# Tanh gates among the SiLUs, a later first group for the second half, and the gated product side by side in DRAM

## The diff under test

The sigmoids of the two merge gates become `tanh(x/2)`; VectorE forms `(tanh + 1) * y` and the factor 0.5 moves into the residual add behind w_out. The order of the merge changes on all engines, the SiLUs of the convolution are issued in parts among the gates, and the second half's norm is spread over several steps. The product a lies in SBUF and in DRAM with 4 channel groups side by side as the last index, one store per half and unit of 4 chunks (4 before) and one load per stack (4 before); channels are put in an order that fits this in the weights. The halo's product is stored in two parts. Halo temporaries get a ring of 4. At the start the load of the second half waits for the statistics of the first, and its root and norm come earlier.

```diff
+def merge_steps(p):
+    a, b = 2 * p, 2 * p + 1
+    steps = [(a, 0, "b"), (a, 0, "a"), (b, 0, "b"), (a, 1, "b"), (a, 1, "a"), (b, 0, "a"), (b, 1, "b"), (b, 1, "a")]
+    return steps + [(n, i, w) for i in (2, 3) for n in (a, b) for w in "ba"]
+
+def shifted(rows):
+    return bass.AP(tensor=rows.tensor, offset=rows.offset, ap=[[4, 4]] + [list(a) for a in rows.ap])
...
-    a_d = nc.dram_tensor("a", [DC, P, HALO + NH * TT], BF16, kind="Internal").ap()
+    a_d = nc.dram_tensor("a", [2, P, HALO + NH * TT, 4], BF16, kind="Internal").ap()
...
-    stack = sregb[:, 0:NSTACK * 4 * SCOLS].rearrange("p (r g n) -> p r g n", g=4, n=SCOLS)
+    stack = sregb[:, 0:NSTACK * 4 * SCOLS].rearrange("p (r n g) -> p r n g", g=4, n=SCOLS)
...
                                 m = pe.matmul(psum[b][32 * g:32 * g + 32, :], wc[:, 4 * cc + g, q, :],
-                                              stack[:, r % NSTACK, g, 4 * q:4 * q + TT], q == 0, q == 7)
+                                              stack[:, r % NSTACK, 4 * q:4 * q + TT, g], q == 0, q == 7)
...
         def pe_merge(p):
-            for i in range(4):
-                wb, wa = take(p, ("gb", i)), take(p, ("ga", i))
-                for n in halves(p):
+            wb, wa = {}, {}
+            for n, i, w in merge_steps(p):
+                cs = (2 * i, 2 * i + 1)
+                if w == "b":
...
         def act_start():
...
             act.activation(sq_H, h_H, AF.Square).then_inc(act_step, ("H", "ffn1", "sq", 7))
+            act_root(1, "ffn1")
+            act_root("H", "ffn1")
...
-            if p == 0:
-                act.wait_ge(dve_step, ("H", "mix", "mask"))
-                act.dma_start(a_d[:, :, 0:HALO].rearrange("c p n -> p c n"), a_H).then_inc(landed["ah"], 0)
...
+        def act_store_a(n, u):
+            if n == "H":
+                act.wait_ge(dve_step, ("H", "mix", "mask", u))
+                act.dma_start(a_d[u, :, 0:HALO, :], a_H[:, u]).then_inc(landed["ah%d" % u], 0)
+            else:
+                act.wait_ge(dve_step, (n, "mix", "a", 4 * u + 3))
+                act.dma_start(a_d[u, :, HALO + n * TT:HALO + (n + 1) * TT, :], am[:, n % 2, u]).then_inc(a_out[n % 2][u], (n, u))
...
-            for j in range(4):
-                act.dma_start(stack[32 * j:32 * j + 32, r % NSTACK, :, :],
-                              a_d[c, :, n * TT + 1 + j:n * TT + 1 + j + SCOLS].rearrange("(g p) t -> p g t", p=32)).then_inc(stack_in[r % NSTACK], (n, c, j))
+            rows = a_d[u, 32 * b:32 * b + 32, n * TT + 1:n * TT + 1 + SCOLS, :].rearrange("p t g -> p (t g)")
+            act.dma_start(stack[:, r % NSTACK], shifted(rows)).then_inc(stack_in[r % NSTACK], (n, c))
...
+        def act_gate(n, ps_name, label, bias, c):
+            act.wait_ge(dve_step, ("c", "halfb"))
+            out = gate_ring(n, label, c).open(act, (n, "mix", label, c), dve_step, (n, "mix", "merged", c))
+            out = gate_of(n, label, c, out)
+            act.wait_ge(group, (n, "mix", ps_name, c))
+            act.activation(out, ps_of(n, "mix", ps_name, c), AF.Tanh, bias=halfb[:, bias + c:bias + c + 1], scale=0.5).then_inc(
+                act_step, (n, "mix", label, c))
 
         def act_merge(p):
...
+            a, b = 2 * p, 2 * p + 1
+            for n, i, w in merge_steps(p):
+                c = 2 * i
+                if (n, i, w) == (a, 0, "b"):
+                    act_conv_out(a, (0, 1, 2, 3))
+                    act_gate(a, "gb", "gbs", 8, 0)
+                    act_conv_mean(b)
+                    act_conv_out(a, (4, 5))
+                    act_gate(a, "gb", "gbs", 8, 1)
+                    act_conv_out(a, (6, 7))
+                    act_conv_root(b)
+                    act_warm(AF.Silu)
+                elif w == "b":
+                    act_gate(n, "gb", "gbs", 8, c)
+                    act_gate(n, "gb", "gbs", 8, c + 1)
+                else:
+                    act_gate(n, "ga", "gas", 0, c)
+                    act_gate(n, "ga", "gas", 0, c + 1)
+                if (n, i, w) == (b, 0, "b"):
+                    act_conv_out(b, (0, 1, 2, 3))
...
+                if (n, i, w) == (a, 1, "b"):
+                    act_conv_out(b, (4, 5))
+                if (n, i, w) == (a, 1, "a"):
+                    act_conv_out(b, (6, 7))
...
+        def dve_gated(n, c, gate, branch, label):
+            t = gate_of(n, gate, c)
+            dve.wait_ge(act_step, (n, "mix", gate, c))
+            dve.wait_ge(group, (n, "mix", branch, c))
+            dve.scalar_tensor_tensor(t, t, 1.0, psum[bank[n, "mix", branch, c]][:, :], ALU.add, ALU.mult).then_inc(dve_step, (n, "mix", label, c))
...
+            if what == "mix":
+                dve.scalar_tensor_tensor(h, psum[bank[n, what, "o", c]][:, :], 0.5, h, ALU.mult, ALU.add).then_inc(dve_step, (n, what, "h", c))
...
             sp_load_h(0)
-            sp.wait_ge(slot_cast[0], 0)
+            sp.wait_ge(group, (0, "ffn1", ("sum", 6)))
             sp_load_h(1)
```

More of the change, by code:

```diff
@@ L31 @@
 NSTACK = 4
+NTMPH = 4
 LATE = ()
@@ L242, in build_program @@
     warm = sb("warm", [P, 2], F32)
+    halfb = sb("halfb", [P, 16], F32)
     sqb = sb("sqb", [P, TT], BF16)
+    tmpH = sb("tmpH", [P, NTMPH, HALO], F32)
     tmpf = sb("tmpf", [P, NTMP, TT], F32)
@@ L293, in build_program @@
     tmpb = tmpf[:, :, :].bitcast(BF16)
-    tmp_H = big[:, 12256:12288]
-    banks, tmps, sqs = Ring(NBANK), Ring(NTMP), Ring(NSQ)
+    banks, tmps, sqs, tmpHs = Ring(NBANK), Ring(NTMP), Ring(NSQ), Ring(NTMPH)
     roots = [Ring(1), Ring(1)]
@@ L334, in build_program @@
     xs_in = count("xs_in", 16)
-    a_out = [count("a_out%d" % i, 16) for i in range(16)]
+    a_out = [[count("a_out%d_%d" % (h, u), 16) for u in range(2)] for h in range(2)]
     stack_in = [count("stack_in%d" % i, 16) for i in range(NSTACK)]
-    landed = {k: count("landed_" + k, 16) for k in ("vecs", "vb", "prep", "xh", "mem", "ah")}
+    landed = {k: count("landed_" + k, 16) for k in ("vecs", "vb", "prep", "xh", "mem", "ah0", "ah1")}
     before = {}
@@ L350, in build_program, with gate_ring, gate_of @@
     slot_freed = {}
+    def gate_ring(n, label, c):
+        return sqs if n % 2 == 1 and label == "gbs" and c < 2 else tmps
+    def gate_of(n, label, c, i=None):
+        ring = gate_ring(n, label, c)
+        i = ring.at[n, "mix", label, c] if i is None else i
+        return (sqf if ring is sqs else tmpf)[:, i, :]
     def direct(n, what):
@@ L520, in pe_conv_stat @@
             else:
-                b = psum[banks.open(pe, (n, "conv", "csum"), dve_step, (n, "conv", "mrstd"))]
+                b = psum[banks.open(pe, (n, "conv", "csum"), act_step, (n, "conv", "mu"))]
             pe.wait_ge(pool_step, (n, "conv", "csum", 7))
@@ L558, in pe_merge @@
         def pe_merge(p):
-            for i in range(4):
-                wb, wa = take(p, ("gb", i)), take(p, ("ga", i))
-                for n in halves(p):
-                    for cc in range(2):
-                        c = 2 * i + cc
+            wb, wa = {}, {}
+            for n, i, w in merge_steps(p):
+                cs = (2 * i, 2 * i + 1)
+                if w == "b":
+                    if n == 2 * p:
+                        wb[i] = take(p, ("gb", i))
+                    for cc, c in enumerate(cs):
                         b = banks.open(pe, (n, "mix", "yb", c), dve_step, (n, "mix", "t2", c))
-                        pe_group(b, TT, (n, "mix", "yb", c), DC, lambda k: wb[:, k, cc * P:(cc + 1) * P], lambda k: vm[:, n % 2, k, :],
+                        pe_group(b, TT, (n, "mix", "yb", c), DC, lambda k: wb[i][:, k, cc * P:(cc + 1) * P], lambda k: vm[:, n % 2, k, :],
                                  lambda k: (dve_step, (n, "mix", "m", k)))
@@ L568, in pe_merge @@
                         b = banks.open(pe, (n, "mix", "gb", c), act_step, (n, "mix", "gbs", c))
-                        pe_group(b, TT, (n, "mix", "gb", c), DC, lambda k: wb[:, k, 256 + cc * P:256 + (cc + 1) * P],
+                        pe_group(b, TT, (n, "mix", "gb", c), DC, lambda k: wb[i][:, k, 256 + cc * P:256 + (cc + 1) * P],
                                  lambda k: xn_of(n)[:, k, :], None, late)
-                    for cc in range(2):
-                        c = 2 * i + cc
+                    if n == 2 * p + 1:
+                        drop(p, ("gb", i), (n, "mix", "gb", 2 * i + 1))
+                else:
+                    if n == 2 * p:
+                        wa[i] = take(p, ("ga", i))
+                    for cc, c in enumerate(cs):
                         b = banks.open(pe, (n, "mix", "ga", c), act_step, (n, "mix", "gas", c))
-                        pe_group(b, TT, (n, "mix", "ga", c), DC, lambda k: wa[:, k, 256 + cc * P:256 + (cc + 1) * P],
+                        pe_group(b, TT, (n, "mix", "ga", c), DC, lambda k: wa[i][:, k, 256 + cc * P:256 + (cc + 1) * P],
                                  lambda k: xn_of(n)[:, k, :])
-                    for cc in range(2):
-                        c = 2 * i + cc
```

(146 more changed lines are left out.)

55 lines of the change are left out of this document (28 added, 27 removed).

## What the kernel has to compute

```python
def conformer_conv_branch(a_val, a_gate, conv_w, conv_b, ln_g, ln_b, w_a_out):
    a = a_val * jax.nn.sigmoid(a_gate)
    a = causal_depthwise_conv(a, conv_w, conv_b)          # width 31
    a = jax.nn.silu(layer_norm(a, ln_g, ln_b))
    return a @ w_a_out

def reference(...):
    h = x
    h = h + 0.5 * swiglu(rms_norm(h, ffn1_norm), ffn1_w_gu, ffn1_w_down)
    n = rms_norm(h, mix_norm)
    p = n @ w_in + b_in
    a_val, a_gate, b_u, b_v, g_a, g_b = jnp.split(p, split_at, axis=-1)
    y_a = conformer_conv_branch(a_val, a_gate, ...)
    y_b = spatial_gating_branch(b_u, b_v, ...)            # gelu, layer norm, 128x128 causal mix
    merged = jax.nn.sigmoid(g_a) * y_a + jax.nn.sigmoid(g_b) * y_b
    h = h + merged @ w_out
    h = h + memory_cross_attention(rms_norm(h, xattn_norm), rms_norm(mem, mem_norm), w_q, w_kv, w_o)
    h = h + 0.5 * swiglu(rms_norm(h, ffn2_norm), ffn2_w_gu, ffn2_w_down)
    return rms_norm(h, final_norm)
```

## Where the time went without the edit

| | |
|---|---|
| time, median of 3 runs | 3401.96 us (3400.08 to 3404.28) |
| profiled execution, its own time | 3421.33 us |
| its span (slowest core, core 3) | 3419.8 us; all cores 3386.5 to 3419.8 us |
| mean granted TensorE clock | 0.980 on core 3, 0.990 at most (core 5) |
| TensorE busy | 3316.8 us, 97% |
| VectorE busy | 1188.8 us, 35% |
| ScalarE busy | 1076.6 us, 31%, of it 117 table loads, 150.1 us |
| GpSimd busy | 534.7 us, 16% |
| stack loads (DRAM a to SBUF) | 256 issues of 135.0 KB, 5.4 us to landing |

### Profiler output for the unedited kernel

How to read it: one execution, slowest core, us unless ns; L and a number is a source line. 1 busy time by engine, 2 the same in 40 slices (tenths; PEclk the granted TensorE clock), 3 DMA queues, 4 the chain that set the end, 5 groups by cost and what they waited for, 6 DMA issues and landing times.

```text
span 3419.8 us, 48422 instructions; the slowest of 8 cores (3386.5 to 3419.8 us)
## 1 busy us (share of the span) xinstructions
PE 3316.8 (97%) x17631; PEld 1508.6 (44%) x17631; DVE 1188.8 (35%) x1902; ACT 1076.6 (31%) x1796; POOL 534.7 (16%) x471
## 2 busy tenths in 40 slices
PE   7999889999999999999999999999999999899998
PEld 2444335444444443444444444444444444344443
DVE  2113443542332245353142135535233224535322
ACT  3112363342121236253221124535312113625211
POOL 0002040222100204031120012112211010403101
PEclk8899899999999999999999999999999999999999
DMA  9547877576661244223243137222236124522211
GB/s 208 145 98 177 187 170 151 125 193 148 185 197 55 100 129 124 77 72 124 88 161 124 59 117 174 84 76 92 97 115 191 60 88 131 134 74 75 75 60 70
DMA packets 104231, 411.17 MB, mean 120 GB/s; under 512 B 12480, under 2 KB 53696, under 8 KB 72384
## 3 DMA queue, kind: packets, MB, share of 16 engines
q1 hardware_dynamic: 47376, 300.25, 25.1%
q0 software_dynamic: 9504, 63.97, 11.5%
q10 hardware_dynamic: 47120, 43.86, 5.9%
HBM read 386.99 MB, written 85.00 MB: 138 GB/s over the span
## 4 chain that ended last, share of the span: by engine, by line
PE 86%; DVE 4%; issue 3%; ACT 3%; DMA 2%; ACTq 1%; DVEq 0%; POOL 0%; POOLq 0%; SPq 0%
PE ps L86 85%; DVE sb_big L95 2%; ACTq L124 1%; ACT L92 1%; DVE sb_xnT L98 1%; DMA sb_sreg<-a 1%; ACT sb_tmpf L92 1%; DMA a<-sb_big 0%; DMA sb_hT<-x 0%; ACT root L92 0%; PE ps L89 0%; ACT sb_big L92 0%; DVE sb_bst L115 0%; DMA sb_wslots<-w 0%; PE root L86 0%
## 5 line engine op out<-in xcount | busy, mean ns | idle before, releaser
L86 PE MATMUL ps<-sb_xnT,sb_wslots 128*128 128x512 bf16 x8192 | 1840.3, 385 | 45.3 <-DVE sb_tmpf L95 24.7
L86 PEld LDWEIGHTS ps<-sb_xnT,sb_wslots 128*128 128x128 bf16 x8192 | 806.5, 99 | 1029.8 <-issue 149.9
L86 PE MATMUL ps<-sb_big,sb_wslots 128*128 128x512 bf16 (+1 forms) x5520 | 1087.4, 355 | 6.1 <-DVE sb_big L98 3.2
L86 PEld LDWEIGHTS ps<-sb_big,sb_wslots 128*128 128x128 bf16 x5520 | 493.3, 98 | 577.9 <-issue 10.2
L95 POOL TENSOR_TENSOR sb_accq<-sb_accq,sb_sqf 128x512 f32<-128x512 f32 x267 | 339.9, 1273 | 1829.0 <-ACT sb_sqf L92 1816.0
L95 DVE TENSOR_TENSOR sb_big<-ps,sb_tmpf 128x512 bf16<-128x512 f32 x416 | 287.0, 692 | 968.7 <-PE ps L86 887.5
L92 ACT ACTIVATE sb_tmpf<-ps 128x512 f32<-128x512 f32 x352 | 209.3, 597 | 891.7 <-PE ps L86 891.4
L92 ACT ACTIVATE sb_tmpf<-ps,sb_vecs 128x512 f32<-128x512 f32 x256 | 174.7, 688 | 397.7 <-PE ps L86 386.9
L92 ACT ACTIVATE sb_sqf<-sb_hT 128x512 f32<-128x512 f32 x215 | 135.3, 629 | 511.0 <-DVE sb_hT L98 403.2
L86 PE MATMUL ps<-sb_wslots,sb_xnT 128*128 128x512 bf16 x1024 | 229.8, 383 | 13.0 <-DVE sb_big L95 9.6
L98 DVE SCALAR_TENSOR_TENSOR sb_hT<-ps,sb_hT 128x512 f32<-128x512 f32 x128 | 88.4, 691 | 429.3 <-PE ps L86 429.3
(11 more groups left out here) (95 smaller groups left out, 1144.4 us busy)
## 6 DMA issues: line engine op xcount, KB each, us to landing
sb_wslots<-wscratch SPq DMA_DIRECT2D x138, 1024.0 KB, 4.8
sb_wslots<-w POOLq DMA_DIRECT2D x50, 1024.0 KB, 14.7
wscratch<-sb_wslots SPq DMA_DIRECT2D x46, 1024.0 KB, 11.7
sb_sreg<-a ACTq DMA_DIRECT2D x256, 135.0 KB, 5.4
sb_wslots<-wscratch SPq DMA_DIRECT2D x48, 704.0 KB, 4.0
sb_sreg<-x SPq DMA_DIRECT2D x12, 2048.0 KB, 11.5
sb_hT<-x SPq DMA_DIRECT2D x32, 512.0 KB, 7.5
y<-sb_hT SPq DMA_DIRECT2D x32, 512.0 KB, 9.9
```

Source lines behind the costliest of these rows:

```text
L86: return Ins(self.e and self.e.matmul(out, lhsT, rhs, start=start, stop=stop))
```

## Expected

TensorE, busy for 97% of the span, was taken to bound the kernel, so only waits and lower-clock time could come off. 32 + 10 + 5 + 1 - 2 = 46 us off 3402 us gave 3356 us, range 3328 to 3388 us.

## Timing with the edit

Run time went up by 2.1%.

The changed kernel took 3479.27 us as the median of four runs, before 3401.07 us. The ratio, in which the profiled run still counts, is 1.0207 with a 95% interval from 1.0153 to 1.0261. The kernel is slower; whether by as much as 2%, the interval leaves open.

The account below looks back on a forecast made before the run.

Parts of the forecast that it names:

- the half rate: Convolution's moving operand read with a step of four: 64 groups, 122 us, might run at half speed, ending about 3478 us; one chance in ten.
- fewer issues: On ScalarE's queue, fewer DMA issues were to give about 1 us.
- The merge: First gate behind four SiLUs without a table load, second half's convolution groups later: 8 of 9.1 us per pair, 32 us off.
- The halo: At the projection v: storing in two parts with 256-byte pieces, the first early, takes off 8 us and 2 us of clock.
- The start: In the first 420 us: earlier load of the second half and the root ahead of the SiLUs take off 5 us.

## Review

### Why the prediction was wrong

The forecast was 3356 us, faster, and the kernel became slower by 63 us (3464 against 3401 us).

**The main cause is the read of the convolution's moving operand with a step of four bf16 elements.** Its group of 32 matmuls takes 3.8 us instead of 1.91 us, and there are 64 groups. The same read put alone into the kernel before made it 92 us slower (3491.82 against 3399.95 us), and taking it out of the changed kernel with its stack transfer cut in four made that 98 us faster (3347 against 3445 us). Taken out of the changed kernel by itself it gave back only 30 us (3434 against 3464 us), since a second cost stood behind it: the single transfer of a stack. Either of the two alone leaves the kernel slower than before (3434 and 3445 against 3401 us), and they overlap, so that their prices depend on the order in which they are taken out; the step is the larger one in both orders (98 against 87 us, 30 against 19 us).

The step of the prediction that failed is its sum. It named the half rate as the strongest way to the other side and priced it at 122 us (the convolution's line grew by 119.7 us), but gave it one chance in ten and put it at nothing in the sum. No row of before bore on that chance in either direction. And it entered the new transfers only as a gain of 1 us from fewer issues, where they cost 19 us. That its time for the case of the half rate, 3478 us, lies near the measured 3464 us is in part luck: of the 122 us only 92 to 98 us reached the end, and the single transfer was not in it. The Trainium skill, "SBUF — State Buffer", section "Door 1: The DMA port swizzle", says that two hits in a 16-byte line keep full bandwidth and that a step is free up to 8 bf16 elements. The measurement goes against that for this engine: 8-byte steps have two hits in a line and ran at half the rate, and a step of 8 at a quarter.

**Missed altogether: the single transfer of a stack.** The one transfer of 540 KB landed every 5.2 us against the 3.9 us that a group needs. In the changed kernel the slow groups hid most of that, so it cost 19 us there (3464 against 3445 us with the transfer cut in four); with the contiguous read it cost 87 us (3434 against 3347 us). The trace narrows down why it is slow: from 1262 to 1284 us of the kernel with the contiguous read, where up to three of these loads stand queued behind one another, their queue's packets took 25.4% of the time of 16 DMA engines, which is the work of 4.1 engines. So the bytes were not moved by all 16 engines at once. The Trainium skill, "DMA: Bandwidth & Descriptors", section "Why a DMA increments its semaphore by 16 and not by 1", has the rule that fits: the number of engines is the largest one up to 16 that divides the slowest dimension of both patterns. Here that is 4, from the source's [4, 32, 2160] (4 shifts, 32 rows, 2160 elements). The 4.1 engines agree with it, and so does what the cut did (32 rows outermost); that it was the size of that dimension and not the number of issues was not tried by itself.

**The merge was right, in its mechanism and about right in size.** The forecast took 8 us per pair off, 32 us in all, for a first gate behind four SiLUs without a table load and for later first groups of the second half. TensorE's wait for the gated products, 25.9 us in all, went to none, and three table loads stand in the second pair's merge instead of six. That tanh and SiLU do without a load between them, which was an assumption, is shown by the timeline: four SiLUs begin at 1382.56 us and the tanh at 1385.40 us, with no load between. From the start of the same 992 feed-forward matmuls in one pair to that in the next took 814.6 to 816.1 us before, 805.7 to 808.8 us with the new gates and order on the old storage, and 806.6 to 811.3 us with both costs removed, so about 8 and 7 us per pair came. In the changed kernel itself 10 to 12 us came back per pair, but the step of four hides some 5 us of waits in the kernel before as well (with the step alone a pair took 25.7 us longer there, its groups 30.6 us), and these are not the merge's.

**More came in the first pair than was forecast.** With both costs removed, the 992 matmuls behind it began at 668 to 681 us, most often 677 us, against 707 to 712 us before: 32 us by the medians, where 23 us had been forecast (8 us of the merge, 10 us of the halo, 5 us of the start). One source of it the prediction did not count: a wait of 5.8 us of TensorE for VectorE's copies from PSUM into a weight slot, in the page before beside the convolution's group, is in none of the changed kernels. The change also moves VectorE's norm of the second half behind these copies: before, eight copies (4.87 us), the eight products of the norm (5.36 us) and eight more copies followed each other; now all 16 copies come first (9.64 us).

**The halo was right in its mechanism and hidden.** It was forecast that a store of the halo in two parts would free the projection v, 8 us and 2 us of clock. In the changed kernel the wait stayed at 9.1 us (9.6 us before), since the issue of one stack load held ScalarE for 20.71 us; with the transfer cut in four it was 1.7 us, and with the old storage 11.6 us.

**The start** was sized at 5 us, and about 3 us came. In the first 60 us TensorE lost 14.0 us behind ScalarE, 5.6 us for the first weights and 1.0 us behind VectorE, and 12.4, 4.7 and 5.5 us before. The stretch in which it first runs on without a break begins at 38.2 to 41.0 us on the six cores that kept their clock, where it began at 41.0 to 44.5 us.

The account: the change without the step and with the transfer cut in four is worth 3347 - 3401 = -54 us (46 us had been forecast for it), the step adds 98 us and the single transfer 19 us more, +63 us in all. The 3347 us belong to a kernel that does the same transfers and the same work but reads its stacks in the wrong order; the fastest one with the right values is the changed kernel with the old storage, 3359 us.

### What to carry to other kernels

When a layout is changed to suit the transfers, read the innermost step that the matmul's moving operand gets from it: here a step of 2 bf16 elements cost 5%, steps of 3, 4 and 8 cost half as much again, twice and four times the time, and on this kernel, which is bound by TensorE, 92 to 98 of some 120 us were paid. Look at the outermost dimension of a transfer before merging several into one: one transfer with 4 entries outermost landed more slowly than four with 32 rows. And when undoing one cost returns less than it took, look for a second one behind it before doubting the first.

### What the runs showed of the hardware

- 32 matmuls of 512 columns in four column groups took 1.91, 2.01, 2.91 and 3.79 us for steps of 1, 2, 3 and 4 bf16 elements in the moving operand, and 64 of 256 columns 1.93 us at step 1 and 7.51 us at step 8. Four groups that read neighbouring elements took 1.92 us at step 1, and four that read the same ones 3.86 us at step 4, so neither costs more than the step does.
- VectorE's product with a bf16 output written at the same step of four took 1358 ns instead of 750 ns. It costs little on the path here: the kernel that keeps this write and has the other two costs removed is the fastest measured, 3347 us.
- One 540 KB load, from a source of 4 x 32 rows, kept about four DMA engines busy and landed every 5.2 us while others stood behind it.
- Four SiLUs and the tanh behind them ran on ScalarE without a table load between (1382.56 and 1385.40 us in the changed kernel).
- An issue of a DMA can itself block its engine: 20.71 us for one 540 KB load on ScalarE's queue, where others took 0.51 us.
